# Two more tiles of the first network as seven-product pairs, and the order of the casts ahead of them

### Which function is being tuned?

```python
def _swiglu(x, w_gate, w_up, w_down):
    return (jax.nn.silu(x @ w_gate) * (x @ w_up)) @ w_down

# first_block, with D_MODEL = 1024, D_FF = 2816, SEQ = 512
h = _layer_norm(ALPHA * h + 0.5 * _swiglu(h, ffn1_w_gate[l], ffn1_w_up[l], ffn1_w_down[l]), ln1_g[l], ln1_b[l])
```

### What was edited?

In the first network tiles 2 and 3 become pairs as well, so that two plain tiles are left there (of 22 tiles 20 are pairs, 18 before). The other two networks keep four plain tiles. In the first network ScalarE casts block 3's weights, then the four operand sums, ahead of tile 0's silu; VectorE makes the operand sums and their low parts right behind the copies of x, ahead of tile 0's product.

```diff
-FIRST_FAST = (4, 0, 0)
+FIRST_FAST = {"f1": (2, 0, 0), "f2": (4, 0, 0), "f3": (4, 0, 0)}
...
             # ScalarE, ffn
+                    if first == 2:
+                        hi_stream(ph, 0)
+                        turned_high(first_pair(ph), (T3, T1, T2, T4))
                     for j in range(2 * first):
                         if j == 2 * first - 2:
                             pair_hi(first_pair(ph))
...
-                        if j or ph.base == 0 or part:
+                        if j or (ph.base == 0 or part) and first != 2:
                             hi_stream(ph, j)
-                        if j == 3:
+                        if j == 3 and first > 2:
                             turned_high(first_pair(ph), (T3, T1))
...
             # VectorE, ffn
+                    if first == 2:
+                        turn_operand(first_pair(ph))
+                        turned_low(first_pair(ph), (T3, T1, T2, T4))
                     for j in range(2 * first):
                         if j % 2:
                             hidden(ph, j, t0, scale)
                         if j or ph.base == 0 or part:
                             lo_stream(ph, j)
-                        if j == 3:
+                        if j == 3 and first > 2:
                             turn_operand(first_pair(ph))
                             turned_low(first_pair(ph), (T3, T1))
```

More of the change, by code:

```diff
@@ L329, in build @@
                 ph = phases[f"f{f + 1}_up{part}"]
-                for m in range(FIRST_FAST[part], tiles):
+                for m in range(FIRST_FAST[ph.name[:2]][part], tiles):
                     PAIRS[ph.name, m] = Pair(len(PAIRS), f, ph, m)
@@ L340, in first_pair @@
         def first_pair(ph):
-            return pair_of(ph, FIRST_FAST[int(ph.name[-1])])
+            return pair_of(ph, FIRST_FAST[ph.name[:2]][int(ph.name[-1])])
         raw_ready = [sem(f"raw_ready{i}") for i in range(RAW)]
@@ L733, in build @@
         SUM_STEPS = KD - 1
-        OPENING = {p.n for p in PAIR_LIST if p.m == FIRST_FAST[int(p.ph.name[-1])]}
+        OPENING = {p.n for p in PAIR_LIST if p.m == FIRST_FAST[p.ph.name[:2]][int(p.ph.name[-1])]}
         class Counts:
@@ L1377, in ffn @@
                     ph, down = phases[f"{name}_up{part}"], phases[f"{name}_down{part}"]
-                    t0, first = part_tile0(ph.name), FIRST_FAST[part]
+                    t0, first = part_tile0(ph.name), FIRST_FAST[name][part]
+                    if first == 2:
+                        hi_stream(ph, 0)
+                        turned_high(first_pair(ph), (T3, T1, T2, T4))
                     for j in range(2 * first):
@@ L1727, in ffn @@
                     ph, down = phases[f"{name}_up{part}"], phases[f"{name}_down{part}"]
-                    first = FIRST_FAST[part]
+                    first = FIRST_FAST[name][part]
                     for j in range(2 * first):
@@ L2813, in ffn @@
                 for part in range(len(PARTS)):
-                    ph, first = phases[f"{name}_up{part}"], FIRST_FAST[part]
+                    ph, first = phases[f"{name}_up{part}"], FIRST_FAST[name][part]
                     if ph.base == 0:
```

### What does the profiler show before the change?

How to read it: one execution, slowest core, us unless ns; L and a number is a source line. 1 busy time by engine, 2 the same in 40 slices (tenths; PEclk the granted TensorE clock), 3 DMA queues, 4 the chain that set the end, 5 groups by cost and what they waited for, 6 DMA issues and landing times.

```text
span 1600.6 us, 25970 instructions
## 1 busy us (share of the span) xinstructions
PE 1584.2 (99%) x10319; PEld 1422.4 (89%) x10319; DVE 1035.4 (65%) x1470; ACT 794.7 (50%) x1355; POOL 533.4 (33%) x329
## 2 busy tenths in 40 slices
PE   8999999999999999999999999999999999999999
PEld 7989989998888888889898989998768989898998
DVE  5946749567565767556944948657863594584962
ACT  4534536557445455346443526557474353352641
POOL 3150322355563343123140231444333314033142
PEclk9999999999999999999999999999999999999999
DMA  7332334352221445232233343351113224334332
GB/s 205 104 108 82 111 99 116 112 148 72 73 73 53 131 122 156 66 79 80 80 110 96 99 119 106 107 158 47 40 41 79 80 79 119 93 94 118 106 106 80
DMA packets 296066, 157.92 MB, mean 99 GB/s; under 512 B 5265, under 2 KB 292618, under 8 KB 295946
## 3 DMA queue, kind: packets, MB, share of 16 engines
q1 hardware_dynamic: 295946, 156.26, 34.3%
HBM read 154.14 MB, written 2.10 MB: 98 GB/s over the span
## 4 chain that ended last, share of the span: by engine, by line
PE 88%; DVE 6%; ACT 3%; issue 1%; DMA 1%; POOL 0%; SPq 0%; DVEq 0%; POOLq 0%
PE bank L2735 10%; PE bank L2739 10%; PE bank L2736 10%; PE bank L611 9%; PE bank L612 9%; PE bank L615 9%; PE bank L2629 2%; PE bank L2625 2%; PE bank L2626 2%; PE bank L655 2%; PE bank L654 2%; PE bank L659 2%; PE bank L3208 2%; PE bank L634 1%; PE bank L635 1%
## 5 line engine op out<-in xcount | busy, mean ns | idle before, releaser
L519 POOL TENSOR_TENSOR wlo<-wraw,whi 128x1024 fp32r<-128x1024 f32 (+1 forms) x121 | 286.5, 2373 | 366.9 <-ACT whi L514 366.9
L514 ACT CAST whi<-wraw 128x1024 fp32r<-128x1024 f32 (+1 forms) x268 | 274.8, 1029 | 210.1 <-PE bank L615 80.8
L1723 POOL TENSOR_TENSOR hid<-hval,hid 128x512 fp32r<-128x512 f32 x54 | 104.6, 1937 | 512.5 <-ACT hid L1341 512.5
L519 DVE TENSOR_TENSOR wlo<-wraw,whi 128x1024 fp32r<-128x1024 f32 (+1 forms) x147 | 186.3, 1270 | 33.3 <-ACT whi L514 26.2
L1853 DVE SCALAR_TENSOR_TENSOR res<-res,bank 128x512 f32<-128x512 f32 x78 | 52.6, 684 | 215.5 <-PE bank L615 124.3
L611 PE MATMUL bank<-ahi,whi 128*128 128x512 f32 x430 | 171.7, 399 | 0.0
L612 PE MATMUL bank<-alo,whi 128*128 128x512 f32 x430 | 167.7, 390 | 0.0
L611 PE MATMUL bank<-hid,whi 128*128 128x512 f32 x316 | 123.2, 390 | 0.0
L612 PE MATMUL bank<-hid,whi 128*128 128x512 f32 x316 | 123.0, 389 | 0.0
L2735 PE MATMUL bank<-turned_hi,wsum_hi 128*128 128x256 f32 x432 | 104.4, 278 | 4.0 <-ACT bank L1322 4.0
L615 PE MATMUL bank<-ahi,wlo 128*128 128x512 f32 x430 | 107.6, 389 | 0.0
(11 more groups left out here) (433 smaller groups left out, 4211.6 us busy)
## 6 DMA issues: line engine op xcount, KB each, us to landing
wraw<-in_ffn_w_gate SPq DMA_DIRECT2D x42, 512.0 KB, 3.9
wraw<-in_ffn_w_up SPq DMA_DIRECT2D x42, 512.0 KB, 4.6
wraw<-in_ffn_w_down SPq DMA_DIRECT2D x32, 512.0 KB, 4.5
wraw<-in_w_in SPq DMA_DIRECT2D x30, 512.0 KB, 3.9
wraw<-in_w_gate SPq DMA_DIRECT2D x21, 512.0 KB, 3.9
wraw<-in_w_up SPq DMA_DIRECT2D x21, 512.0 KB, 4.4
wraw<-in_w_out SPq DMA_DIRECT2D x16, 512.0 KB, 4.8
wraw<-in_w_down SPq DMA_DIRECT2D x16, 512.0 KB, 4.5
```

Source lines behind the costliest of these rows:

```text
L514: eng.copy(high_of(b)[:, 0:n], raw_of(b)[:, 0:n]).then_inc(hi_ready, 1)
L519: eng.tensor_tensor(low_of(b)[:, 0:n], raw_of(b)[:, 0:n], high_of(b)[:, 0:n], ALU.subtract).then_inc(LO[b][0], 1)
L1723: pool.tensor_tensor(hlo[:, p.m, :], hval[:, p.tile % 2, :], hhi[:, p.m, :], ALU.subtract).then_inc(hidden_ready, 1)
```

### What were the times without the change?

| | us |
|---|---|
| median of 3 runs | 1602.28 (1600.77 to 1603.95) |
| the profiled execution's own time | 1602.47 |
| its span in the profile | 1600.6 |
| TensorE (PE) busy | 1584.2 (99%) |
| VectorE (DVE) busy | 1035.4 (65%) |
| ScalarE (ACT) busy | 794.7 (50%) |
| GpSimd (POOL) busy | 533.4 (33%) |
| from 22.5 to 66 us of the span (43.5 us): PE / DVE / ACT / POOL busy | 43.05 / 35.84 / 19.95 / 13.97 |

### What was expected?

TensorE was taken to bound the kernel where the change acts: 5.9 us of waiting against 2.7 us saved, 3.2 us net, gave 1605.5 us, between 1602.5 and 1609 us (chances: faster 0.10, within 0.2% 0.40, slower 0.50).

### What happened to the run time?

Run time stayed within half a per cent, up by 0.39%.

The kernel takes 1609.12 us (median of 5 runs, 1607.22 to 1609.94) against 1602.28 us (5 runs, 1600.77 to 1604.38): a ratio of 1.0039, 95% interval 1.0028 to 1.0049, so 4.5 to 7.9 us slower. The profiled execution took 1609.12 us, its span 1607.3 us.

What follows compares the result with a forecast made beforehand.

Steps and rivals of the forecast that it cites:

- The bound and the saving: TensorE is busy for nearly the whole stretch where the change acts; each converted tile saves 1.36 us, two 2.7 us.
- The waits: At the first pair TensorE waits about 4.5 us, then 0.5 us; the next pair's gate costs about 0.9 us more.
- The start of VectorE's chain: VectorE, free at 23.8 us after copying x, makes four operand sums in 4.7 us, their low parts by 33.0 us.
- The predicted time: Whole kernel: 1605.5 us, between 1602.5 and 1609 us.
- The net loss: Whole kernel: 5.9 us of TensorE waiting against 2.7 us saved, 3.2 us net.
- The way to a time that is not slower: TensorE's later waits absorb the lost time, so only the saving stays, at about 1599.6 us.

Runs made afterwards that it cites:

- a kernel with the same 4.5 us wait and the same half clock: The changed kernel with block 3's low part made by VectorE, ahead of the operand sums, in place of GpSimd: 1606.58 us, ratio 1.0028 to before.

### Why the time went up, and where the prediction was right and wrong

The main cause: VectorE does its operand sums and their low parts (11.4 us, from 23.8 to 35.2 us) ahead of everything else that TensorE needs next, and TensorE, which is busy 99% of the span and reaches the first pair 22 us sooner than before, waits for it 1.6 and 4.5 us; the granted clock then falls to half and costs about 1.7 us more. Two saved eighths of a tile, 2.7 us, stand against that. With most of that preparation left out (and tile 0's product ahead of the rest) and the same 20 pairs the kernel took 1602.1 us against 1603.2 us for the kernel before, and the first part ended 1.4 us sooner than before, not 7.9 us later.

- **The bound and the saving** were right: TensorE bounds, and each added pair saves 1.36 us. Without the waits the first part gained 1.4 of the 2.7 us; at least 0.6 us of the rest went into a wait for the next pair's gate.
- **The waits**: the prediction put 4.5 us inside the first pair's first product, 0.5 us around the second and 0.9 us at the next pair's gate, 5.9 us in sum. Measured were 6.1 us, all of it up to the end of the first product: 1.6 us ahead of it, for the operand sums' low parts, and 4.5 us for the gate's low part. That the sums agree is luck: the first wait was 1.6 us too short, and the other two did not come. TensorE, at half clock behind its wait, reached the next pair's gate late enough itself: with the clock held at 2.4 GHz, by matmuls put into the wait, it did wait 0.6 us there, and again not at the second product beyond the 0.45 us for a copy that every opening pair has.
- **The start of VectorE's chain** made the first wait too short: the prediction took 1.2 us for the first operand sum, from a stretch in which GpSimd stood still. It took 3.4 us, for GpSimd was still subtracting block 3's low part, and all that followed on VectorE was 2.2 us late. With that subtraction given to VectorE the first sum took 1.2 us, VectorE was done 1.2 us earlier (counted from its copies of x), and TensorE waited 0.4 in place of 1.6 us ahead of the first pair.
- **A term was missing**: what a wait of 4.5 us does to TensorE's clock. From 38.9 to 45.75 us it was granted 1.2 GHz, and the matmuls in that time took 1.7 us longer. With 36 matmuls into an unused bank put into the wait it stayed at 2.4 GHz; that kernel took 1607.1 us, and its first part ended 3.0 us sooner (the slower step, next, was not there either).
- **Another 2.1 us** went into a slower step between matmuls (0.118 in place of 0.113 us) through the rest of the first part. Its cause is open: a kernel with the same 4.5 us wait and the same half clock had the fast step. So the 2.1 us belong to that profile, and whether each run of the change has them was not tried.
- **The predicted time**, 1605.5 us, was 3.6 us short; 1609.12 us lies 0.1 us above the range's upper end, 1609 us. The net loss came out at 6.8 us for 3.2 us: the waits in sum as sized, and the clock and the step, 3.8 us that no term of the prediction held, on top.
- **The way to a time that is not slower**, that later waits absorb the loss, did not come: from the end of the first part to the last pair of the first network the distance between the kernels stays 7.9 us (the third part's pairs end at 305.84 and 313.74 us).
- **What the prediction did not see**: the order costs by itself. With four plain tiles, none converted, and the operand sums ahead of tile 0's product, the kernel took 1610.7 us: that product frees the bank of block 4 and started at 39.1 in place of 23.7 us, and TensorE waited 6.7 us for it.

### What carries over to other kernels?

When work is moved ahead on an engine off the critical path, list what it pushes back: every buffer that is released and every operand that is made behind it, with the time at which the bound engine will want it. A duration taken from another stretch of the trace holds for a VectorE operation with both inputs in SBUF only if GpSimd does the same there as in the new place (here 1.22 us became 3.39). And a wait of several microseconds on TensorE is to be priced at more than its length: here 4.5 us of standing still brought 1.7 us of slower matmuls.

### What did the runs show of the hardware?

- A VectorE operation with both inputs in SBUF ended about its own length after GpSimd's subtraction did (3.39 us for 1.22 us); the four copies from PSUM ahead of it took 0.62 us each while GpSimd was subtracting.
- Matmuls of 256 columns at a granted clock of 1.00 have two paces, 0.113 and 0.118 us from start to start. Of the 21 first parts of a network in the seven profiles, six ran wholly or mostly at the slower pace, none of the 42 later parts did. Within a part the pace changed only at a gap between matmuls or at the end of the half clock, and then held to the next gap or the end of the part; in three other first parts some 45 steps were slow between two gaps and the rest fast. The slower pace costs 1.2 us in a part with 28 products and 2.1 us in one with 42. What decides it is open.
